# Waits of VectorE and ScalarE: the newest one attached to the instruction that needs it

## The chip, the cores and the metric

The kernel runs on the 8 cores of one Trainium2 chip, all at once, with no traffic between them. Each core takes one prompt stream of 2048 tokens and two sample streams of 32 tokens (64 in all), and the full set of weights. The time is that of the slowest core, in device microseconds: 4251.61 us as the median of 3 runs (4245.36 to 4251.86).

## What is computed

One layer for both groups of tokens, cut from the reference to its flow:

```python
h = _rmsnorm(x, g_mix)
proj = h @ w_in                                      # 2048 columns in, 12296 out
qk_pre, v_m, o_m, if_pre, f_h, i_h, q_h, g_h, gate_a, gate_b = jnp.split(proj, pts, axis=-1)
qk = silu(_causal_conv(qk_pad, w_conv, b_conv))      # width 4, per channel
hm, C1, n1, m1 = _mlstm_chunkwise(q_m, k_m, vm, ig, lf_m, C0, n0, m0)   # 4 heads of 256, a state per stream
hm = _rmsnorm(hm, g_mnorm) * sigmoid(o_m)
oh, S1 = _hgrn2_chunkwise(qh, k_h, vh, lf_h, S0)     # 8 heads of 128, a state per stream
oh = _rmsnorm(oh, g_hnorm) * silu(g_h)
u = sigmoid(gate_a) * (hm @ w_branch_a) + sigmoid(gate_b) * (oh @ w_branch_b)
x = x + u @ w_out
h2 = _rmsnorm(x, g_ffn)
x = x + square(relu(h2 @ w_ff1)) @ w_ff2             # 2048 -> 8192 -> 2048
...
y = _rmsnorm(x, g_final)
```

## The kernel before

A core cuts its prompt into four tiles of 512 tokens, and the 64 sample tokens are a fifth, which rides with the fourth. The weights come as pieces of 1 MB, read from memory as float32 and written as bfloat16 into a ring of six slots (`wslot`), 512 times in all. Dense products go in groups of 16 matmuls through PSUM banks 0 to 3 in turn; a group may start when the one four before it has been read out of its bank by ScalarE or VectorE, and when its weights have landed. Between the dense groups a fixed list of steps deals out the blocks of the two recurrences (128 tokens a block, 32 for a sample stream), the norms and the transposes, which use banks 4 to 7; each engine walks this list in the same order and picks out its own work. Engines meet by counting semaphores: each instruction adds to one, and `Queue.wait_ge` issues a wait ahead of the instruction that needs it, unless that engine has already waited for as high a value. So every instruction of an engine stands behind all earlier waits of that engine.

Of the kernel before, what the change touches and what calls it, by code (L numbers as in the profile page):

```python
# [9 lines left out]
ALU = mybir.AluOpType  # L10
# [41 lines left out]
class Queue:  # L52
# [5 lines left out]
    def wait_ge(self, sem, value):  # L58
        if self.seen.get(sem, 0) < value:
            self.engine.wait_ge(sem, value)  # L60
            self.seen[sem] = value


class Buf:
# [451 lines left out]
def emit(past):  # L516
# [507 lines left out]
                held[5] = (ar, "rs.ln", T.id, b)  # L1024

    def scalar_program():
        act = Queue(nc.scalar)
        A = nc.scalar.activation

        def sigmoid(out, in_, tmp, *name):  # L1030

# [28 lines left out]

        def load(name, out, in_, *key):
            act.wait_ge(*Q[name].last())
            nc.scalar.dma_start(out=out, in_=in_).then_inc(*Q[name](*key))

        def blk_load(name, v, src, T, b):
# [12 lines left out]
        for i_step, s in enumerate(steps):  # L1078
            k = s[0]
            if k == "conv":  # L1080
# [3 lines left out]
                act.wait_ge(*pd.at("mm", g))  # L1084
                if was["pad"]:
                    act.wait_ge(*vd.at("acc", was["pad"]))
                nc.scalar.copy(out=pad[:, :, 3:3 + sl], in_=PSF(bank_of(g), 0, T.n).rearrange("p (a b) -> p a b", a=1 if T.p else 2)).then_inc(*ad("free", g))
                act.wait_ge(*ad.last())
                if was["acc"]:
                    act.wait_ge(*vd.at("silu", was["acc"]))  # L1090
# [9 lines left out]
            elif k == "qh":  # L1100
# [1 line left out]
                st = stage(T, slot[0], BF16, T.NB, 4, T.LB)  # L1102
                act.wait_ge(*pd.at("mm", g))
                staged(slot)
                nc.scalar.copy(out=st[:, :, j, :], in_=PSF(bank_of(g), 0, T.n).rearrange("p (a b) -> p a b", a=T.NB)).then_inc(*ad("free", g))
            elif k == "tok":
                _, T, kind, u, b, g, slot = s
                st = stage(T, slot[0], BF16, T.blocks, 512)
                act.wait_ge(*pd.at("mm", g))
                staged(slot)  # L1110
                nc.scalar.copy(out=st[0:T.rows, b, :], in_=PSF(bank_of(g), 0, 512, T.rows)).then_inc(*ad("free", g))
            elif k == "fh":
                _, T, u, j, g, slot = s
                st = stage(T, slot[0], F32, T.NB, 4, T.LB)
# [151 lines left out]
            elif k == "rm.num":  # L1266
# [3 lines left out]
                act.wait_ge(*pr.at("intra", *t, hp))  # L1270
                if hp:
                    act.wait_ge(*vr.at("num", *t, 0))
                nc.scalar.copy(out=isb[l, :, :], in_=PSF((4, 6)[hp], 0, 512, LB).rearrange("p (a c) -> p a c", a=2)).then_inc(*ar("isb", *t, hp))
            elif k == "rm.den":
                _, T, b = s
                l, t = slice(0, T.LB), (T.id, b)
# [12 lines left out]
            elif k == "rm.state":  # L1289
                _, T, b, hp = s  # L1290
                for h in (2 * hp, 2 * hp + 1):
                    act.wait_ge(*vr.at("C", T.id, b, h))
                    nc.scalar.copy(out=Cbf[:, h, :, :], in_=Cm[:, h, :, :]).then_inc(*ar("Cbf", T.id, b, h))
            elif k == "rm.turn":
                _, T, b = s
                act.wait_ge(*vr.at("n", T.id, b, 3))
                nc.scalar.copy(out=nbf[:], in_=nm[:]).then_inc(*ar("nbf", T.id, b))
            elif k == "C.round":
                _, T, b = s
                act.wait_ge(*Q["Cin"].at(b))  # L1300
                act.wait_ge(*Q["nin"].at(b))
                for h in range(4):
                    nc.scalar.copy(out=Cbf[:, h, :, :], in_=Cm[:, h, :, :]).then_inc(*ar("C.round", T.id, b, h))
                nc.scalar.copy(out=nbf[:], in_=nm[:]).then_inc(*ar("C.round", T.id, b))
            elif k == "S.round":
                _, T, b = s
                act.wait_ge(*Q["Sin"].at(b))
                nc.scalar.copy(out=Sbf[:], in_=Sm[:]).then_inc(*ar("S.round", T.id, b))
            elif k == "rh.decay":
                _, T, b, u, i = s  # L1310
                LB, j0, t = T.LB, 4 * u, (T.id, b, u)
                qhin, iin, fin = rh_in(b, LB)
                k_, a_, w_, e_, qt, kt, qx, kx, khtm, ss, rs = rh_views(LB)
                if i == 0:
                    act.wait_ge(*Q[f"fin{b % 2}"].at(T.id, b))
                    if u:
                        act.wait_ge(*vr.at("kx", T.id, b, 0))
                    for jj in range(4):
                        j = j0 + jj
                        A(out=w_[:, jj, :], in_=fin[:, j, :], func=AF.Ln, scale=oml_t[:, j:j + 1], bias=lb_t[:, j:j + 1]).then_inc(  # L1320
                            *(ar("w.ln", *t) if jj == 3 else ar("w.ln", *t, jj)))
                elif i == 1:
                    act.wait_ge(*vr.at("w.mid", *t))
                    A(out=e_[:], in_=w_[:], func=AF.Exp).then_inc(*ar("e.mid", *t))
                    A(out=w_[:], in_=w_[:], func=AF.Exp, scale=-1.0).then_inc(*ar("w.inv", *t))
                    act.wait_ge(*vr.at("qt", *t))
                    A(out=e_[:], in_=a_[:], func=AF.Exp).then_inc(*ar("e.all", *t))
                else:
                    act.wait_ge(*vr.at("w.end", *t))
                    A(out=w_[:], in_=w_[:], func=AF.Exp, scale=-1.0).then_inc(*ar("w.end", *t))  # L1330
                    A(out=aref[:, 2, :], in_=aref[:, 1, :], func=AF.Exp).then_inc(*ar("aref", *t))
            elif k == "rh.score":
                _, T, b, u = s
                l, t = slice(0, T.LB), (T.id, b, u)
                khtm = rh_views(T.LB)[8]
                act.wait_ge(*pr.at("kxT", *t))
                nc.scalar.copy(out=khtm[l, :, :], in_=PSB(5, 0, 512, T.LB).rearrange("p (a c) -> p a c", a=4)).then_inc(*ar("khtm", *t))
            elif k == "rh.out":
                _, T, b, u = s
                j0, t = 4 * u, (T.id, b, u)  # L1340
                fin = rh_in(b, T.LB)[2]
                e_ = rh_views(T.LB)[3]
                o4 = PSF(6, 0, 512).rearrange("p (a c) -> p a c", a=4)[:, :, 0:T.LB]
                act.wait_ge(*pr.at("o", *t))
                act.wait_ge(*vr.at("kx", *t))
                A(out=e_[:], in_=o4, func=AF.Square).then_inc(*ar("o.sq", *t))
                nc.scalar.copy(out=fin[:, j0:j0 + 4, :], in_=o4).then_inc(*ar("o", *t))
                act.wait_ge(*vr.at("S", *t))
                nc.scalar.copy(out=Sbf[:, j0:j0 + 4, :], in_=Sm[:, j0:j0 + 4, :]).then_inc(*ar("Sbf", *t))
            elif k == "rh.norm":  # L1350
                _, T, b = s
                rs = rh_views(T.LB)[10]
                act.wait_ge(*pr.at("ss", T.id, b))
                A(out=rs[:], in_=PSF(5, 0, T.LB), func=AF.Ln, scale=1.0 / 1024.0, bias=eps_t[:, :]).then_inc(*ar("rs.ln", T.id, b))
                act.wait_ge(*ar.last())
                A(out=rs[:], in_=rs[:], func=AF.Exp, scale=-0.5).then_inc(*ar("rs", T.id, b))

    def vector_program():
        dve = Queue(nc.vector)
        TT = lambda out, in0, in1, op: nc.vector.tensor_tensor(out=out, in0=in0, in1=in1, op=op)  # L1360
        STT = lambda out, in0, scalar, in1, op0, op1: nc.vector.scalar_tensor_tensor(out=out, in0=in0, scalar=scalar, in1=in1, op0=op0, op1=op1)  # L1361
        SCAN = lambda out, d0, d1, init, op0, op1: nc.vector.tensor_tensor_scan(out=out, data0=d0, data1=d1, initial=init, op0=op0, op1=op1)
        COPY = lambda out, in_: nc.vector.tensor_copy(out=out, in_=in_)
        TS1 = lambda out, in0, s1, op0: nc.vector.tensor_scalar(out=out, in0=in0, scalar1=s1, scalar2=None, op0=op0)  # L1364

        def fill(ap, value, *name):
            nc.vector.memset(ap, value).then_inc(*vd(*name))

        for s in steps:
            k = s[0]  # L1370
            if k == "begin":
                dve.wait_ge(*Q["cst"].at("ident"))
                COPY(ident_b[:], cst[:, CO_ID:CO_ID + 128]).then_inc(*vn("ident"))
                nc.vector.memset(eps_t[:], EPS).then_inc(*vn("eps"))
            elif k == "setup":
                fill(hist_p[:], 0.0, "hist")
                fill(ones_f[:], 1.0, "ones_f")
# [13 lines left out]
                COPY(mneg1[:], cst[:, CO_MNEG:CO_MNEG + 128]).then_inc(*vd("setup"))  # L1391
                TT(oml_t[:], par[:, PO_LBL:PO_LBL + 8], par[:, PO_LBL + 8:PO_LBL + 16], ALU.subtract).then_inc(*vd("oml"))
                dve.wait_ge(*ad.at("lb"))
                nc.vector.tensor_scalar(out=oml_t[:], in0=lb_t[:], scalar1=-1.0, scalar2=1.0, op0=ALU.mult, op1=ALU.add).then_inc(*vd("oml2"))
                dve.wait_ge(*vd.last())
                TS1(noml_t[:], oml_t[:], -1.0, ALU.mult).then_inc(*vd("noml"))
            elif k == "zero":
                v = (Cbf, nbf, nm, m_in, Cm, Sbf, Sm, Pt0)[s[1]]
                nc.vector.memset(v[:], 0.0).then_inc(*vr("zero", s[1]))
            elif k == "conv":  # L1400
                _, T, kind, u, j, g, c, cv, place, was = s
                pad, acc, sg, sl = conv_views(T, cv, place)
# [74 lines left out]
            elif k == "last.sum":  # L1477
                _, T, b, place = s
                if place == "end":
                    LB, sc = T.rows, 4 + b if T.p else 13  # L1480
                    dve.wait_ge(*ad.at("sq", T.id, b, 3))
                    nc.vector.tensor_reduce(out=ssq[0:LB, sc:sc + 1], in_=ssq4[0:LB, b if T.p else 4, :], axis=mybir.AxisListType.X,
                                            op=ALU.add).then_inc(*vn("sum", T.id, b))
            elif k == "last.scale":
                _, T, b, place, i, n = s
# [149 lines left out]
            elif k == "rh.out":  # L1635
# [5 lines left out]
                for jj in range(4):  # L1641
# [1 line left out]
                    STT(Sm[:, j, :], Sm[:, j, :], aref[:, 2, jj:jj + 1], PSF(7, jj * 128, 128), ALU.mult, ALU.add).then_inc(  # L1643
                        *(vr("S", *t) if jj == 3 else vr("S", *t, jj)))
                dve.wait_ge(*ar.at("o.sq", *t))
                nc.vector.tensor_reduce(out=ss[:, u, :], in_=e_[:].rearrange("p a b -> p b a"), axis=mybir.AxisListType.X,
                                        op=ALU.add).then_inc(*vr("ss", *t))
            elif k == "rh.norm":
                _, T, b = s
# [299 lines left out]
```

## Time and profile before

| | before |
|---|---|
| median of 3 runs | 4251.61 us |
| the profiled execution | 4251.2 us |
| its span, slowest core | 4250.2 us |
| spans of the 8 cores | 4227.9 to 4250.2 us |
| TensorE matmuls busy | 4033.7 us, 95% of the span, 22402 of them |
| VectorE busy | 1352.2 us, 32%, 2519 instructions |
| ScalarE busy | 1367.7 us, 32%, 2732 instructions |
| memory traffic over the span | 286 GB/s |

A busy engine is one that executes an instruction; a wait issued by itself, like other instructions that only steer, is not counted as busy. The chain of waits is followed back from the last instruction: at each step to what released it, or to the instruction before it on the same engine. In it "issue" is time in which the engine waited for nothing that the profile shows, and a name such as DVEq is the engine's sequencer, the part that takes instructions from the queue. DVE is VectorE, ACT is ScalarE, PE is TensorE.

### The profile page before, as it was taken

How to read it: one execution, taken by the hardware profiler on the slowest of the kernel's cores; microseconds unless marked ns; L12 is line 12 of the kernel's file. 1: busy time of each engine (PE TensorE's matmuls, PEld its weight loads, DVE VectorE, ACT ScalarE, POOL GpSimd, SP SyncE). 2: the span in 40 equal slices, each digit the busy share in tenths (PEclk: the TensorE clock that was granted, in tenths of full speed). 3: DMA queues.
4: the chain of work that ended last, by engine and by line, in shares of the span. 5: the costliest groups of instructions: out<-in, count | busy, mean ns of one | idle time of the engine just before them, and what ended most of it. 6: DMA issues, size and time to landing. Idle time of an engine off the chain costs nothing.

```text
span 4250.2 us, 59678 instructions; the slowest of 8 cores (4227.9 to 4250.2 us)
## 1 busy us (share of the span) xinstructions
PE 4033.7 (95%) x22402; PEld 1938.9 (46%) x22402; DVE 1352.2 (32%) x2519; ACT 1367.7 (32%) x2732; POOL 273.2 (6%) x517
## 2 busy tenths in 40 slices
PE   6989789999999999999999989979999999899999
PEld 3444344444454444444544434444444444444444
DVE  4435353324234432142344322224523312310012
ACT  4445455203333331124333321143434211122212
POOL 0000000000000000000000000000000000000000
PEclk9999899999999999999999999989999999999999
DMA  9998888997888889987888899858898897577775
GB/s 182 194 202 161 187 174 177 203 179 149 163 166 158 152 165 197 161 159 141 164 160 153 157 200 161 161 126 164 161 165 167 189 166 132 112 124 131 123 124 120
DMA packets 125265, 682.87 MB, mean 161 GB/s; under 512 B 15120, under 2 KB 37656, under 8 KB 51000
## 3 DMA queue, kind: packets, MB, share of 16 engines
q0 software_dynamic: 73872, 536.94, 74.3%
q1 hardware_dynamic: 32384, 120.43, 8.3%
q10 hardware_dynamic: 18728, 21.70, 1.9%
q8 instruction: 184, 3.01, 0.3%
q14 instruction: 97, 0.79, 0.1%
HBM read 1157.17 MB, written 58.74 MB: 286 GB/s over the span
## 4 chain that ended last, share of the span: by engine, by line
PE 81%; DMA 9%; ACT 4%; DVE 3%; issue 2%; ACTq 0%; POOL 0%; DVEq 0%; SPq 0%; POOLq 0%
PE psb L800 45%; PE psb L807 31%; DMA wslot<-wu 7%; DMA rr<-qS 1%; DMA iS<-aa 1%; PE psb L914 1%; DVE uh L1361 1%; PE psb L880 1%; DVE Cm L1361 1%; DVE rr L1360 1%; PE psb L831 1%; DMA xt<-xp 1%; ACT rq L1153 1%; ACT rr L1281 0%; DVE rr L1364 0%
## 5 line engine op out<-in xcount | busy, mean ns | idle before, releaser
L800 PE MATMUL psb<-ht,wslot 128*128 128x512 bf16 x4096 | 917.5, 385 | 54.1 <-DMA wslot<-wu 39.4
L800 PE MATMUL psb<-uh,wslot 128*128 128x512 bf16 x4096 | 905.0, 380 | 7.5 <-DVE uh L1360 4.2
L807 PE MATMUL psb<-wslot,aa 128*128 128x512 bf16 x4096 | 900.1, 379 | 1.2 <-ACT rr L1159 1.2
L800 PEld LDWEIGHTS psb<-ht,wslot 128*128 128x128 bf16 x4096 | 402.7, 99 | 548.6 <-issue 91.3
L800 PEld LDWEIGHTS psb<-uh,wslot 128*128 128x128 bf16 x4096 | 396.1, 98 | 475.5 <-issue 16.2
L807 PEld LDWEIGHTS psb<-wslot,aa 128*128 128x128 bf16 x4096 | 395.5, 98 | 470.0 <-issue 6.4
L1360 DVE TENSOR_TENSOR xt<-psb,xt 128x512 f32<-128x512 f32 x320 | 221.1, 691 | 953.3 <-PE psb L807 952.9
L1666 POOL DMA_DIRECT2D wslot<-wu x512 | 272.5, 537 | 3917.2 <-PE psb L800 2371.1
L1153 ACT ACTIVATE rq<-psb 128x512 f32<-128x512 f32 (+1 forms) x320 | 166.7, 521 | 690.2 <-PE psb L800 678.9
L1360 DVE TENSOR_TENSOR rr<-psb,aa 128x512 f32<-128x512 f32 x128 | 88.5, 691 | 521.3 <-PE psb L800 521.3
L1142 ACT ACTIVATE aa<-psb 128x512 f32<-128x512 f32 x128 | 76.4, 597 | 529.9 <-PE psb L800 529.9
L807 PE MATMUL psb<-wslot,uh 128*128 128x512 bf16 x1024 | 227.2, 383 | 9.9 <-DMA wslot<-wu 9.6
L800 PE MATMUL psb<-xt,wslot 128*128 128x512 bf16 x1024 | 234.7, 390 | 0.0
L800 PE MATMUL psb<-hg,wslot 128*128 128x512 bf16 x1024 | 223.6, 379 | 0.0
L1159 ACT ACTIVATE aa<-rq 128x512 bf16<-128x512 f32 x256 | 161.2, 630 | 24.2 <-ACT rq L1153 1.2
L807 PEld LDWEIGHTS psb<-wslot,uh 128*128 128x128 bf16 x1024 | 100.4, 99 | 133.1 <-issue 17.1
L800 PEld LDWEIGHTS psb<-xt,wslot 128*128 128x128 bf16 x1024 | 101.6, 100 | 121.7 <-issue 12.2
L800 PEld LDWEIGHTS psb<-hg,wslot 128*128 128x128 bf16 x1024 | 99.9, 98 | 119.9 <-issue 0.2
L1360 DVE TENSOR_TENSOR rr<-rr 128x512 bf16<-128x512 bf16 (+6 forms) x175 | 102.1, 600 | 96.6 <-ACT rr L1243 49.7
L807 PE MATMUL psb<-wslot,ht 128*128 128x512 bf16 x512 | 116.4, 385 | 6.2 <-DVE ht L1360 4.4
L807 PE MATMUL psb<-wslot,xt 128*128 128x512 bf16 x512 | 120.3, 394 | 0.0
L1361 DVE SCALAR_TENSOR_TENSOR uh<-uh,par 128x512 f32<-128x512 f32 x144 | 108.2, 751 | 26.3 <-ACT uh L1091 15.6
(254 smaller groups left out, 2978.1 us busy)
## 6 DMA issues: line engine op xcount, KB each, us to landing
wslot<-wu POOLq DMA_DIRECT2D x512, 1024.0 KB, 14.8
xt<-xp SPq DMA_DIRECT2D x26, 1024.0 KB, 25.8
yp<-xt SPq DMA_DIRECT2D x12, 1024.0 KB, 13.0
ht<-hS SPq DMA_DIRECT2D x5, 2048.0 KB, 23.2
fS<-aa SPq DMA_DIRECT2D x8, 1024.0 KB, 16.5
rr<-fS ACTq DMA_DIRECT2D x16, 512.0 KB, 15.7
vS<-aa SPq DMA_DIRECT2D x8, 512.0 KB, 12.1
kS<-aa SPq DMA_DIRECT2D x8, 512.0 KB, 13.2
```

Source lines behind the costliest of these rows:

```text
L800: ins = nc.tensor.matmul(out, lhsT=w(kw0 + i, j * 128, (j + 1) * 128), rhs=src[:, :, kc, :] if src.blocked else src[:, kc, 0:n], start=(i ...
L807: ins = nc.tensor.matmul(PSF(bank_of(g), 0, 512, m), lhsT=src[:, b, kc, :] if src.blocked else src[:, kc, b * m:(b + 1) * m], rhs=w(kc, 0, ...
L831: ins = nc.tensor.matmul(out.rearrange("p (a b) -> p a b", a=4) if T.p else out, lhsT=wif[:, kc, gi * 4:gi * 4 + 4], rhs=src[:, :, kc, :] ...
L880: ins = nc.tensor.transpose(out=PSB(bk, c8 * 128, LB), in_=xn[0:LB, (half * 8 + c8) * 128:(half * 8 + c8 + 1) * 128], identity=ident_b[0:L ...
L914: nc.tensor.matmul(PSF(5, h * 128, LB, LB), lhsT=selm[0:4, h, 0:LB], rhs=negM[0:4, b * LB:(b + 1) * LB], start=True, stop=False)
L1142: A(out=sab_of(T)[:, gi * 4 + j, :], in_=PSF(bank_of(g), 0, T.n), func=AF.Sigmoid).then_inc(*ad("free", g))
L1153: A(out=rq[:, 0:T.n], in_=PSF(bank_of(g), 0, T.n), func=AF.Relu).then_inc(*ad("free", g))
L1159: A(out=aT_of(T)[:, i * 4 + j, :], in_=rq[:, 0:T.n], func=AF.Square).then_inc(*ad("a", T.id, part, i * 4 + j))
L1360: TT = lambda out, in0, in1, op: nc.vector.tensor_tensor(out=out, in0=in0, in1=in1, op=op)
L1361: STT = lambda out, in0, scalar, in1, op0, op1: nc.vector.scalar_tensor_tensor(out=out, in0=in0, scalar=scalar, in1=in1, op0=op0, op1=op1)
L1666: nc.gpsimd.dma_start(out=wslot[i][:].rearrange("p a b -> p (a b)"), in_=wu[order[h // 2], :, h % 2 * 4096:(h % 2 + 1) * 4096]).then_inc(* ...
```

## The change

VectorE and ScalarE get a queue that holds back its newest wait. If another wait comes, the one held back is issued by itself, as before, and the newer one is held. If an instruction comes, the wait held back becomes part of that instruction. A DMA issued from ScalarE still has all its waits issued ahead of it. TensorE, GpSimd and SyncE are left as they were, and so are the instructions, their order and the values waited for. All instructions of the two engines are now made through helpers that call `on`; of the many edits of that kind some are shown.

```diff
+class Attached(Queue):
+    def __init__(self, engine):
+        super().__init__(engine)
+        self.newest = None
+
+    def flush(self):
+        if self.newest is not None:
+            self.engine.wait_ge(*self.newest)
+            self.newest = None
+
+    def wait_ge(self, sem, value):
+        if self.seen.get(sem, 0) < value:
+            self.flush()
+            self.newest = sem, value
+            self.seen[sem] = value
+
+    def on(self, instruction):
+        if self.newest is not None:
+            instruction._wait_ge(*self.newest)
+            self.newest = None
+        return instruction
...
     def scalar_program():
-        act = Queue(nc.scalar)
-        A = nc.scalar.activation
+        act = Attached(nc.scalar)
+        A = lambda **form: act.on(nc.scalar.activation(**form))
+        CP = lambda out, in_: act.on(nc.scalar.copy(out=out, in_=in_))
...
         def load(name, out, in_, *key):
             act.wait_ge(*Q[name].last())
+            act.flush()
             nc.scalar.dma_start(out=out, in_=in_).then_inc(*Q[name](*key))
...
                 for h in (2 * hp, 2 * hp + 1):
                     act.wait_ge(*vr.at("C", T.id, b, h))
-                    nc.scalar.copy(out=Cbf[:, h, :, :], in_=Cm[:, h, :, :]).then_inc(*ar("Cbf", T.id, b, h))
+                    CP(out=Cbf[:, h, :, :], in_=Cm[:, h, :, :]).then_inc(*ar("Cbf", T.id, b, h))
...
     def vector_program():
-        dve = Queue(nc.vector)
-        TT = lambda out, in0, in1, op: nc.vector.tensor_tensor(out=out, in0=in0, in1=in1, op=op)
+        dve = Attached(nc.vector)
+        TT = lambda out, in0, in1, op: dve.on(nc.vector.tensor_tensor(out=out, in0=in0, in1=in1, op=op))
...
+        SET = lambda ap, value: dve.on(nc.vector.memset(ap, value))
+        RED = lambda **form: dve.on(nc.vector.tensor_reduce(**form))
+        SS = lambda **form: dve.on(nc.vector.tensor_scalar(**form))
...
```

## Rows read from the trace of the kernel before

**Rows 1.** The page's chain that ended last, shares of the span by engine.
```profile
PE 81%; DMA 9%; ACT 4%; DVE 3%; issue 2%; ACTq 0%; POOL 0%; DVEq 0%; SPq 0%; POOLq 0%
```

**Rows 2.** Waits of TensorE (waited for: us in total, times, longest us).
```profile
PE psb L800 <- DMA wslot<-wu: 39.4, 13, 6.1
...
PE psb L960 <- DVE nm L1361: 12.1, 15, 2.4
```

**Rows 3.** The chain around 1055 us (start us, us, what), in a convolution.
```profile
1054.72 0.82 ACT rr L1091
1055.54 0.03 issue
1055.57 0.02 DVEq L60
1055.59 0.06 issue
1055.64 0.76 DVE rr L1361
```

More of the change, by code:

```diff
@@ L1086, in scalar_program @@
                     act.wait_ge(*vd.at("acc", was["pad"]))
-                nc.scalar.copy(out=pad[:, :, 3:3 + sl], in_=PSF(bank_of(g), 0, T.n).rearrange("p (a b) -> p a b", a=1 if T.p else 2)).then_inc(*ad("free", g))
+                CP(out=pad[:, :, 3:3 + sl], in_=PSF(bank_of(g), 0, T.n).rearrange("p (a b) -> p a b", a=1 if T.p else 2)).then_inc(*ad("free", g))
                 act.wait_ge(*ad.last())
@@ L1104, in scalar_program @@
                 staged(slot)
-                nc.scalar.copy(out=st[:, :, j, :], in_=PSF(bank_of(g), 0, T.n).rearrange("p (a b) -> p a b", a=T.NB)).then_inc(*ad("free", g))
+                CP(out=st[:, :, j, :], in_=PSF(bank_of(g), 0, T.n).rearrange("p (a b) -> p a b", a=T.NB)).then_inc(*ad("free", g))
             elif k == "tok":
@@ L1110, in scalar_program @@
                 staged(slot)
-                nc.scalar.copy(out=st[0:T.rows, b, :], in_=PSF(bank_of(g), 0, 512, T.rows)).then_inc(*ad("free", g))
+                CP(out=st[0:T.rows, b, :], in_=PSF(bank_of(g), 0, 512, T.rows)).then_inc(*ad("free", g))
             elif k == "fh":
@@ L1272, in scalar_program @@
                     act.wait_ge(*vr.at("num", *t, 0))
-                nc.scalar.copy(out=isb[l, :, :], in_=PSF((4, 6)[hp], 0, 512, LB).rearrange("p (a c) -> p a c", a=2)).then_inc(*ar("isb", *t, hp))
+                CP(out=isb[l, :, :], in_=PSF((4, 6)[hp], 0, 512, LB).rearrange("p (a c) -> p a c", a=2)).then_inc(*ar("isb", *t, hp))
             elif k == "rm.den":
@@ L1296, in scalar_program @@
                 act.wait_ge(*vr.at("n", T.id, b, 3))
-                nc.scalar.copy(out=nbf[:], in_=nm[:]).then_inc(*ar("nbf", T.id, b))
+                CP(out=nbf[:], in_=nm[:]).then_inc(*ar("nbf", T.id, b))
             elif k == "C.round":
@@ L1302, in scalar_program @@
                 for h in range(4):
-                    nc.scalar.copy(out=Cbf[:, h, :, :], in_=Cm[:, h, :, :]).then_inc(*ar("C.round", T.id, b, h))
-                nc.scalar.copy(out=nbf[:], in_=nm[:]).then_inc(*ar("C.round", T.id, b))
+                    CP(out=Cbf[:, h, :, :], in_=Cm[:, h, :, :]).then_inc(*ar("C.round", T.id, b, h))
+                CP(out=nbf[:], in_=nm[:]).then_inc(*ar("C.round", T.id, b))
             elif k == "S.round":
@@ L1307, in scalar_program @@
                 act.wait_ge(*Q["Sin"].at(b))
-                nc.scalar.copy(out=Sbf[:], in_=Sm[:]).then_inc(*ar("S.round", T.id, b))
+                CP(out=Sbf[:], in_=Sm[:]).then_inc(*ar("S.round", T.id, b))
             elif k == "rh.decay":
@@ L1336, in scalar_program @@
                 act.wait_ge(*pr.at("kxT", *t))
-                nc.scalar.copy(out=khtm[l, :, :], in_=PSB(5, 0, 512, T.LB).rearrange("p (a c) -> p a c", a=4)).then_inc(*ar("khtm", *t))
+                CP(out=khtm[l, :, :], in_=PSB(5, 0, 512, T.LB).rearrange("p (a c) -> p a c", a=4)).then_inc(*ar("khtm", *t))
             elif k == "rh.out":
@@ L1346, in scalar_program @@
                 A(out=e_[:], in_=o4, func=AF.Square).then_inc(*ar("o.sq", *t))
-                nc.scalar.copy(out=fin[:, j0:j0 + 4, :], in_=o4).then_inc(*ar("o", *t))
+                CP(out=fin[:, j0:j0 + 4, :], in_=o4).then_inc(*ar("o", *t))
                 act.wait_ge(*vr.at("S", *t))
-                nc.scalar.copy(out=Sbf[:, j0:j0 + 4, :], in_=Sm[:, j0:j0 + 4, :]).then_inc(*ar("Sbf", *t))
+                CP(out=Sbf[:, j0:j0 + 4, :], in_=Sm[:, j0:j0 + 4, :]).then_inc(*ar("Sbf", *t))
             elif k == "rh.norm":
@@ L1358, in vector_program @@
     def vector_program():
-        dve = Queue(nc.vector)
-        TT = lambda out, in0, in1, op: nc.vector.tensor_tensor(out=out, in0=in0, in1=in1, op=op)
[L1361 to L1364, printed above, removed]
+        dve = Attached(nc.vector)
+        TT = lambda out, in0, in1, op: dve.on(nc.vector.tensor_tensor(out=out, in0=in0, in1=in1, op=op))
+        STT = lambda out, in0, scalar, in1, op0, op1: dve.on(nc.vector.scalar_tensor_tensor(out=out, in0=in0, scalar=scalar, in1=in1, op0=op0, op1=op1))
+        SCAN = lambda out, d0, d1, init, op0, op1: dve.on(nc.vector.tensor_tensor_scan(out=out, data0=d0, data1=d1, initial=init, op0=op0, op1=op1))
+        COPY = lambda out, in_: dve.on(nc.vector.tensor_copy(out=out, in_=in_))
+        TS1 = lambda out, in0, s1, op0: dve.on(nc.vector.tensor_scalar(out=out, in0=in0, scalar1=s1, scalar2=None, op0=op0))
+        SET = lambda ap, value: dve.on(nc.vector.memset(ap, value))
+        RED = lambda **form: dve.on(nc.vector.tensor_reduce(**form))
+        SS = lambda **form: dve.on(nc.vector.tensor_scalar(**form))
         def fill(ap, value, *name):
-            nc.vector.memset(ap, value).then_inc(*vd(*name))
+            SET(ap, value).then_inc(*vd(*name))
         for s in steps:
@@ L1373, in vector_program @@
                 COPY(ident_b[:], cst[:, CO_ID:CO_ID + 128]).then_inc(*vn("ident"))
-                nc.vector.memset(eps_t[:], EPS).then_inc(*vn("eps"))
+                SET(eps_t[:], EPS).then_inc(*vn("eps"))
             elif k == "setup":
@@ L1393, in vector_program @@
                 dve.wait_ge(*ad.at("lb"))
-                nc.vector.tensor_scalar(out=oml_t[:], in0=lb_t[:], scalar1=-1.0, scalar2=1.0, op0=ALU.mult, op1=ALU.add).then_inc(*vd("oml2"))
+                SS(out=oml_t[:], in0=lb_t[:], scalar1=-1.0, scalar2=1.0, op0=ALU.mult, op1=ALU.add).then_inc(*vd("oml2"))
                 dve.wait_ge(*vd.last())
@@ L1398, in vector_program @@
                 v = (Cbf, nbf, nm, m_in, Cm, Sbf, Sm, Pt0)[s[1]]
-                nc.vector.memset(v[:], 0.0).then_inc(*vr("zero", s[1]))
+                SET(v[:], 0.0).then_inc(*vr("zero", s[1]))
             elif k == "conv":
@@ L1481, in vector_program @@
                     dve.wait_ge(*ad.at("sq", T.id, b, 3))
-                    nc.vector.tensor_reduce(out=ssq[0:LB, sc:sc + 1], in_=ssq4[0:LB, b if T.p else 4, :], axis=mybir.AxisListType.X,
+                    RED(out=ssq[0:LB, sc:sc + 1], in_=ssq4[0:LB, b if T.p else 4, :], axis=mybir.AxisListType.X,
                                             op=ALU.add).then_inc(*vn("sum", T.id, b))
@@ L1645, in vector_program @@
                 dve.wait_ge(*ar.at("o.sq", *t))
-                nc.vector.tensor_reduce(out=ss[:, u, :], in_=e_[:].rearrange("p a b -> p b a"), axis=mybir.AxisListType.X,
+                RED(out=ss[:, u, :], in_=e_[:].rearrange("p a b -> p b a"), axis=mybir.AxisListType.X,
                                         op=ALU.add).then_inc(*vr("ss", *t))
```

## The prediction

> TensorE bounds this kernel: it is busy for 4033.7 us of 4250.2 us, and the matmuls take 81% of the chain that ended last, DMA another 9%. ScalarE and VectorE, where the change acts, hold 4% and 3% of it [rows 1]. They are idle two thirds of the time, so most of their instructions, and with them most of the waits, lie off the path.
>
> The change removes one queued instruction from nearly every step that waits; it moves no work and no order. What one wait costs is seen in the convolution: ScalarE ends at 1055.54, the wait by itself (line 60) ends at 1055.59, and VectorE starts at 1055.64 [rows 3]. So 0.06 us pass behind a wait that is already met. If the wait goes with the instruction, I estimate that 0.03 to 0.05 us of the 0.10 us between the two instructions goes.
>
> The sum: 7% of 4250.2 us is about 300 us of ScalarE and VectorE work in the chain. At some 0.55 us an instruction that is about 550 links (an estimate), and 550 x 0.04 us is 22 us if every link shortens the end. It won't be all: part of the chain runs beside TensorE work that would end barely earlier, and TensorE's idle behind the two engines comes in small pieces, as the 12.1 us in 15 waits at the update of the recurrent state [rows 2]. The weight loads, which already hold TensorE for 39.4 us at one line [rows 2], will take back some of what it gains, as the ring turns no faster. I count half, 11 us.
>
> The strongest way to the other side is that an attached wait saves no time at all, because the release itself and not the wait's own slot fills the 0.10 us, while earlier reads from PSUM move loads into each other; then it ends at 4258 us.
>
> I predict 4240 us, in a range of 4218 to 4256 us. Faster by over 0.2%: 0.56; within 0.2%: 0.35; slower by over 0.2%: 0.09.

## The result

The change made the kernel a little faster. Both medians below stand over all 15 runs; the ratio leaves out the runs in which the cores of a die were disturbed, and so it isn't the quotient of the medians.

| | before | after |
|---|---|---|
| median of 15 runs | 4251.86 us | 4242.61 us |
| ratio of after to before | | 0.9959, 95% interval 0.9943 to 0.9975 |
| the profiled execution | 4251.2 us | 4242.11 us |
| its span, slowest core | 4250.2 us | 4241.1 us |
| median span of its 8 cores | 4240.4 us | 4221.0 us |

Timed again in another set of runs (the fifth experiment below) the ratio was 0.9933, 0.9908 to 0.9958. At a time before of some 4250 us the two ratios stand for 17 us and 28 us.

Of the profile after, these are the lines on the span, the busy times and the instruction queue, and the chain that ended last by engine, which answers to [rows 1].

```profile
span 4241.1 us, 55472 instructions; the slowest of 8 cores (4202.8 to 4241.1 us)
...
PE 4051.7 (96%) x22402; PEld 1942.9 (46%) x22402; DVE 1352.1 (32%) x2519; ACT 1371.2 (32%) x2732; POOL 273.6 (6%) x517
...
PE 86%; DMA 8%; DVE 3%; ACT 2%; issue 1%; POOL 0%; ACTq 0%; SPq 0%; POOLq 0%; DVEq 0%
```

The work is the same: as many instructions count as busy on VectorE and ScalarE, for nearly as long. 59678 - 55472 = 4206 queued instructions are gone; these are the attached waits. The others still stand by themselves. The chain holds more of TensorE and less of ScalarE and "issue". The slowest core of this execution, core 5, had a lower granted clock of TensorE than core 1, and its matmuls were busy for 4051.7 us against 4025.7 us there. The view of all cores shows the two (span and mean granted clock):

```profile
core 1: 4227.4 us, clock 0.981
...
core 5: 4241.1 us, clock 0.974
```

So cores are compared by their median, and the median span is 19 us less.

TensorE's waits, on core 5 of the kernel after, answer to [rows 2] (us in total, times, longest us):

```profile
PE psb L825 <- DMA wslot<-wu: 36.8, 11, 6.8
...
PE psb L985 <- DVE nm L1388: 7.7, 14, 1.6
```

Where TensorE waits for the update of the recurrent state, 12.1 us became 7.7 us. For a sum, all rows of this view in which TensorE waits for one engine were added up on each of the 8 cores, and the median core taken. Left out is one wait for VectorE's residual sums (`xt`), which varies between 2 and 30 us from core to core whatever the kernel. With it counted, the sum for the two engines goes from 141.3 to 117.7 us on the median core, 23.6 us less.

| TensorE waits for, us | before | after |
|---|---|---|
| VectorE | 98.9 | 82.1 |
| ScalarE | 26.3 | 19.0 |
| DMA | 59.2 | 61.0 |

The two engines give back 24.1 us, and 1.8 us of it goes to waits for DMA.

A link is here the step from one instruction to the next, which waits for it. What one link became is seen just ahead of the same update: the chain on core 0 of the kernel before, then on core 1 of the kernel after (start us, us, what).

```profile
2046.38 0.21 ACT sm L1286
2046.60 0.02 issue
2046.62 0.02 ACTq L60
2046.64 0.04 issue
2046.68 0.21 ACT sm L1288
2046.89 0.03 issue
2046.92 0.02 DVEq L60
2046.94 0.05 issue
2046.99 0.16 DVE rr L1364
```

```profile
2031.50 0.21 ACT sm L1053
2031.71 0.02 issue
2031.74 0.22 ACT sm L1053
2031.95 0.03 issue
2031.98 1.14 DVE rr L1391 x4
```

From the first ScalarE instruction to VectorE's it took 0.61 us over two links before and 0.48 us after, 0.065 us less a link; the wait's own piece (line 60) and the 0.04 to 0.05 us behind it are gone. The first link waits for ScalarE's own result, the second is a hand-over between engines; both lose the same. The multiply-adds of [rows 3] give the same number: in the timeline three of them, each waiting for the one before, took 2.46 us before and 2.33 us after, two gaps that lose 0.065 us each (the timeline of VectorE on the slowest core, before and after).

```profile
1059.15 2.46 DVE L1361 SCALAR_TENSOR_TENSOR rr<-rr,par 128x512 f32<-128x512 f32 x3 [0.68 <-ACT rr L1091]
```

```profile
1060.08 2.33 DVE L1388 SCALAR_TENSOR_TENSOR rr<-rr,par 128x512 f32<-128x512 f32 x3 [0.67 <-ACT rr L1053]
```

### The profile page after: what moved, and what is told of

Read it like the earlier page. It is cut to its first block, busy times and chain, and to the rows that moved or that the text cites. A ratio compares the mean times of both kernels' runs of the same rounds, so it can differ in the third digit from the quotient of the medians.

```text
span 4241.1 us, 55472 instructions; the slowest of 8 cores (4202.8 to 4241.1 us)
## 1 busy us (share of the span) xinstructions
PE 4051.7 (96%) x22402; PEld 1942.9 (46%) x22402; DVE 1352.1 (32%) x2519; ACT 1371.2 (32%) x2732; POOL 273.6 (6%) x517
## 4 chain that ended last, share of the span: by engine, by line
PE 86%; DMA 8%; DVE 3%; ACT 2%; issue 1%; POOL 0%; ACTq 0%; SPq 0%; POOLq 0%; DVEq 0%
PE psb L825 49%; PE psb L832 31%; DMA wslot<-wu 5%; DMA iS<-aa 1%; DMA rr<-qS 1%; ACT rr L1053 1%; PE psb L856 1%; DVE rr L1387 1%; PE psb L939 1%; PE psb L905 1%; DMA xt<-xp 1%; DVE Cm L1388 0%; DVE rr L1391 0%; PE psb L968 0%; PE psb L1009 0%
## 5 line engine op out<-in xcount | busy, mean ns | idle before, releaser
L825 PE MATMUL psb<-ht,wslot 128*128 128x512 bf16 x4096 | 931.7, 390 | 47.2 <-DMA wslot<-wu 33.8
L1053 ACT ACTIVATE aa<-psb 128x512 f32<-128x512 f32 x160 | 95.5, 597 | 596.6 <-PE psb L825 576.7
L1053 ACT ACTIVATE rr<-rr 128x512 f32<-128x512 f32 (+9 forms) x317 | 154.0, 504 | 210.1 <-DVE rr L1387 152.1
L1053 ACT ACTIVATE rr<-psb 128x512 f32<-128x512 f32 (+2 forms) x148 | 68.3, 465 | 297.3 <-PE psb L825 214.0
```

The costliest lines, as they stand in the source:

```text
L825: ins = nc.tensor.matmul(out, lhsT=w(kw0 + i, j * 128, (j + 1) * 128), rhs=src[:, :, kc, :] if src.blocked else src[:, kc, 0:n], start=(i ...
L1053: A = lambda **form: act.on(nc.scalar.activation(**form))
```

## The experiments

Theory A is that this shorter link is the whole cause. Rival B is that ScalarE's loads of its function tables (`ACT_TABLE_LOAD` in the traces, 1.28 us each) now run ahead of the wait. Rival C is that fewer queued instructions are cheaper, wherever they stand. The first four runs were timed on one chip, the last two on another, each beside the kernel before. "Idle" below is what TensorE waits for VectorE and ScalarE together, as in the table: 125.2 us before, 101.1 us after. It is read from one execution of each kernel; the kernel before has one trace, from the first set of runs.

### VectorE alone

```diff
-        act = Attached(nc.scalar)
+        act = Apart(nc.scalar)
...
```

`Apart`, a class that this run adds, issues every wait by itself, as the kernel before does.

> Only VectorE's newest wait is attached; ScalarE's waits are all issued by themselves, as before. Theory A (each waiting step on the chains that hold TensorE starts some 0.06 us sooner, so the gain belongs to whichever engine does the waiting there): TensorE's idle behind VectorE shrinks as with the whole change or a little less (from about 112 us to about 102 us), that behind ScalarE stays near 26 us, and the time is 4240 to 4245 us, a ratio of 0.997 to 0.9985 to the kernel before. Rival B (the gain is ScalarE's loads of its function tables, which now run ahead of the wait): nothing is gained here, ratio 0.999 to 1.001. Rival C (there are 4206 fewer instructions for the sequencers to take): about half of the whole gain, as in theory A; this run does not tell A from C.

The ratio is 0.9961 (0.9942 to 0.9981), a larger gain than expected. TensorE waits 91.0 us for VectorE and 25.9 us for ScalarE: the idle falls by 8.3 us, nearly all of it behind VectorE. The waits for DMA are 64.3 us, 5 us more than before. Rival B falls as the whole cause, since no table load is touched here and there is a gain.

### ScalarE alone

```diff
-        dve = Attached(nc.vector)
+        dve = Apart(nc.vector)
...
```

> Only ScalarE's newest wait is attached; VectorE's waits are all issued by themselves, as before. Theory A: TensorE's idle behind ScalarE falls from 26 us to about 20 us, and that behind VectorE by a few us, as VectorE's chains run through ScalarE; the time is 4241 to 4247 us, a ratio of 0.9975 to 0.999. Rival B (table loads ahead of the wait): the whole gain, ratio 0.995 to 0.9965. Rival C (fewer instructions): about half, as in A.

The ratio is 0.9965 (0.9946 to 0.9984), again a larger gain than expected. TensorE waits 20.1 us for ScalarE and 89.3 us for VectorE, 15.8 us less idle. More than half of that lies behind VectorE, whose chains run through ScalarE. The two parts, 8.3 and 15.8 us, add up to the 24.1 us of the whole change. The ratios don't show them as parts: each half reads about 0.9963, and the intervals are too wide to tell a half from the whole. The span of the median core does (the table at the end of this section): 13.8 us less with VectorE alone, 14.1 us less with ScalarE alone, 27.1 us less with both. The waits for DMA rose to 68.4 us here, which takes back some of the gain.

### A spent wait ahead of each attached one

```diff
             self.flush()
-            self.newest = sem, value
+            if self.spent is not None:
+                self.engine.wait_ge(*self.spent)
+            self.newest = self.spent = sem, value
...
```

The spent wait repeats the engine's wait before this one.

> The change as it is, and in addition a wait for a value already reached is issued by itself ahead of every instruction that carries a wait, so the queues hold as many instructions as in the kernel before. Such a wait passes while the engine still executes or while the real wait is still open, so nothing stands between a release and the start. Theory A: the gain stays, 4232 to 4242 us, a ratio of 0.9945 to 0.9975, and the three multiply-adds of a convolution still follow each other in 2.33 us and not 2.46 us. Rival C (the number of queued instructions costs): the gain goes, ratio 0.999 to 1.001. Rival B (table loads): the gain stays.

The ratio is 0.9934 (0.9913 to 0.9955), as good as the whole change's (0.9959 and 0.9933). The first line of its page stands beside a line of the timeline on VectorE:

```profile
span 4233.2 us, 60811 instructions; the slowest of 8 cores (4212.2 to 4233.2 us)
```

```profile
1051.95 2.33 DVE L1390 SCALAR_TENSOR_TENSOR rr<-rr,par 128x512 f32<-128x512 f32 x3 [0.54 <-ACT rr L1055]
```

This kernel queues 60811 instructions, 1133 more than before, and keeps the gain; the multiply-adds take 2.33 us as after the change. So rival C falls: what counts is not how many instructions are queued but what stands between a release and the start. It isn't quite free: the idle is 107.5 us, 6.4 us over the whole change's. The edit does more than the expectation says. It queues 60811 - 55472 = 5339 spent waits, so there is one ahead of each wait and not only of the 4206 attached ones. Where a real wait still stands by itself, the spent one behind it repeats it and stands between the release and the start, as here in the chain on core 0 (line 73 is the real wait, line 80 the spent one); how much of the 6.4 us comes from such places is not shown.

```profile
2047.41 0.02 DVEq L73
2047.43 0.05 issue
2047.48 0.02 DVEq L80
```

### Only waits for an engine's own results

```diff
             self.newest = sem, value
             self.seen[sem] = value
+            if self.own is not None and sem not in self.own:
+                self.flush()
...
+        act.own = (ad.sem, ar.sem, an.sem)
...
+        dve.own = (vd.sem, vr.sem, vn.sem)
```

> A wait is attached only where an engine waits for a semaphore that it counts up itself (its own earlier result); waits for another engine or a DMA are issued by themselves, as before. Theory A, if the own-result links make up most of the chains (sigmoid's three steps, the three multiply-adds of a convolution, the running sums): more than half of the gain, 4239 to 4243 us, ratio 0.9965 to 0.998. Theory A, if it is the hand-over between engines that counts: a quarter of the gain or less, ratio 0.999 to 1.000, and TensorE's idle behind VectorE at the update of the state (12 to 14 us before, 7.7 us after the change) stays at 12 us or more. Rival B: table loads stand before waits for TensorE, so nothing is gained, ratio 0.999 to 1.001.

The ratio is 0.9953 (0.9931 to 0.9975), a larger gain than expected. 59678 - 57854 = 1824 waits are attached, 43% of the 4206, and the idle falls by 15.9 us (89.4 and 19.9 us), 66% of 24.1. At the update of the state the median core waits 9.8 us. So links within an engine carry about two thirds of the gain in idle time, and the hand-overs, by difference, the rest; no run attached the hand-overs alone. The table loads stand behind waits for TensorE again here (the groups of instructions on ScalarE, core 1; behind the second bar stands the idle time ahead of the loads, 52.4 us, and what ended it):

```profile
L1056 ACT ACT_TABLE_LOAD x29 | 37.2, 1283 | 52.4 <-PE psb L827 42.7 <-DVE eps_t L1397 9.0 <-DVE oml_t L1391 0.3
```

With the whole change the same row of core 1 shows that they wait less, 20.2 us:

```profile
L1053 ACT ACT_TABLE_LOAD x29 | 37.2, 1283 | 20.2 <-PE psb L825 11.3 <-DMA xt<-xp 8.4
```

Yet TensorE waits 19.9 us for ScalarE here and 19.0 us there. The loads moved, and it was worth next to nothing.

### The whole change again

> The whole change, timed again beside the kernel before and the next kernel. Theory A (the gain is the shorter step from a release to the start, and the two engines' parts add up): ratio 0.9935 to 0.9965, below the kernel with either engine alone, and TensorE waits near 82 us for VectorE and 19 us for ScalarE (median core, the one wait for the residual sums left out), against 99 and 26 us before. If the parts did not add up (rival: whichever engine is attached, the other or the loads take over), the ratio would be that of one engine alone, 0.996 to 0.9965, or higher.

The ratio is 0.9933 (0.9908 to 0.9958). TensorE waits 82.5 us for VectorE, 19.0 us for ScalarE and 62.5 us for DMA, an idle of 101.5 us. The waits agree with the first trace; the ratio lies lower than the first time, but the two intervals overlap.

### Every wait twice

```diff
+class Twice(Queue):
+    def wait_ge(self, sem, value):
+        if self.seen.get(sem, 0) < value:
+            self.engine.wait_ge(sem, value)
+            self.engine.wait_ge(sem, value)
+            self.seen[sem] = value
...
-        act = Queue(nc.scalar)
+        act = Twice(nc.scalar)
...
-        dve = Queue(nc.vector)
+        dve = Twice(nc.vector)
...
```

> The kernel before, with every wait of VectorE and ScalarE issued twice, one right behind the other; nothing is attached. The second passes at once when the first does, so it adds just one queued instruction between a release and the start. Theory A in its plain form (what the change saves is the time that the wait's own place in the queue takes behind the release): each waiting step grows by as much as the change took away, the three multiply-adds of a convolution take 2.56 to 2.60 us instead of 2.46, TensorE waits some 24 us longer for the two engines, and the ratio is 1.003 to 1.006. Theory A in another form (the place of a wait that is met costs little, and what is saved is the start of the instruction behind it, which cannot be made ready while a wait stands by itself before it): the multiply-adds take 2.48 to 2.52 us, TensorE waits up to 10 us longer, ratio 1.000 to 1.0025.

Two runs count here, too few for an interval: 4290.0 and 4301.4 us against some 4250 us beside them. That is about 1% more, where 0.3 to 0.6% was expected. The profiled execution is read by its cores, whose spans were 4227.9 to 4250.2 us in the kernel before; the first line of its page, TensorE's waits at the update of the state on core 1 (11 to 16 us before, 7.7 us on most cores after the change) and the chain ahead of that update follow.

```profile
span 4300.4 us, 65019 instructions; the slowest of 8 cores (4276.0 to 4300.4 us)
```

```profile
PE psb L968 <- DVE nm L1369: 19.7, 16, 3.6
```

```profile
2072.11 0.21 ACT sm L1294
2072.32 0.02 issue
2072.34 0.02 ACTq L67
2072.36 0.04 issue
2072.40 0.02 ACTq L68
2072.41 0.04 issue
2072.46 0.21 ACT sm L1296
```

The two waits (lines 67 and 68) stand one behind the other, and the link takes 0.35 us, where it took 0.30 us with one wait and 0.24 us with none. In the timeline of VectorE the multiply-adds start 0.92 to 0.93 us apart:

```profile
1038.59 0.75 DVE L1369 SCALAR_TENSOR_TENSOR rr<-rr,par 128x512 f32<-128x512 f32 x1 [0.66 <-ACT rr L1099]
1039.52 0.75 DVE L1369 SCALAR_TENSOR_TENSOR rr<-rr,par 128x512 f32<-128x512 f32 x1 [0.17 <-DVE rr L1369]
```

Three of 0.75 us each in 2.46 us make 0.86 us from start to start before and three in 2.33 us make 0.79 us after. So each wait in the queue adds some 0.05 to 0.07 us to a link, the second like the first: theory A in its plain form. The idle is 160.0 us (122.9 and 37.1), 34.8 us more for 5341 more waits, where 24 us were expected. The span grew by more than that, 48.5 us on the median core of the two traces. TensorE's matmuls account for 12 us of it: they were busy for 4044.9 us on the median core, against 4032.6 us before, at a median granted clock of 0.976 against 0.980.

The six runs side by side. Idle is as above; the span is that of the median core, as the median over the runs behind each ratio (over the two runs where there is no ratio), and its change is taken to the kernel before on the same chip (4247.0 us for the first four, 4238.3 us for the last two).

| kernel | idle, us | median core's span, us | change, us |
|---|---|---|---|
| VectorE alone | 116.9 | 4233.2 | -13.8 |
| ScalarE alone | 109.4 | 4232.9 | -14.1 |
| spent wait ahead | 107.5 | 4222.1 | -24.9 |
| only own results | 109.3 | 4228.1 | -18.9 |
| whole change again | 101.5 | 4211.2 | -27.1 |
| every wait twice | 160.0 | 4284.3 | +46.0 |

The two halves add up to the whole in time too, though not in the proportion of their idle (8.3 and 15.8 us less), which comes from single executions.

## Why the prediction came true, and what in it was off

The prediction was 4240 us, 11 us less than before, for a change that attaches waits to instructions. By the ratios of the timed runs it fell by 17 us in one set of runs and by 28 us in another.

**What bounds the kernel.** The prediction held that TensorE sets the time and that the change can act only where TensorE waits for VectorE or ScalarE. That is right. The busy time of the two engines hardly changed, and TensorE's waits for them fell from 125.2 to 101.1 us on the median core, while the cores' median span fell by 19 us. The main cause of the outcome is this: a wait that stands by itself puts about 0.065 us between a release and the start of the instruction, and attaching it takes that away on every link of the chains that hold TensorE. With every wait issued twice instead, TensorE waited 34.8 us longer than before; with a wait for a value already reached put ahead of every wait of the change, the queues held 1133 more instructions than before and the time still fell as much (a ratio of 0.9934), so the number of queued instructions is not the cause.

**The price of a wait.** The prediction took 0.03 to 0.05 us of the 0.10 us between two instructions, and counted with 0.04. It measured 0.065 us: three multiply-adds in a row went from 2.46 to 2.33 us, and a chain of two links ahead of the state's update from 0.61 to 0.48 us. This term was too small by over a third. The prediction left part of the gap standing behind the wait; in fact both the wait's own 0.02 us and the 0.04 to 0.05 us behind it went.

**The links on the path.** It took the two engines' 7% of the chain, divided by 0.55 us an instruction and got 550 links; it counted 22 us for them and then half of that. Counted in the chain of core 0 before, the two engines hold some 750 instructions of 0.41 us, and some 440 of them stand right behind a wait by itself. So the links were too many and their price too small: 440 x 0.065 us is 29 us and not 22 us. Against 29 us the half comes near the 17 us of the first set of runs and takes off far too much for the 28 us of the second, so the forecast owes some of its nearness to luck. TensorE's waiting fell by 24.1 / 0.065, some 370 links' worth, out of 4206 attached waits: most of them lay off the path, as the prediction held.

Of the two reasons for the half, the first, that part of the chain runs beside work that would end barely earlier, fits 370 links' worth out of 440. The second, that the loads of weights take back some of the gain, is small: the waits for DMA rose from 59.2 to 61.0 us, and to 62.5 us in the second trace. With one engine's waits alone attached they were 64.3 and 68.4 us; but in one execution of the whole change they lie between 52.5 and 71.2 us from core to core, so these rises are not clear of scatter.

**The way to the other side.** The prediction named as the strongest rival that an attached wait saves no time, because the release itself fills the 0.10 us. That was wrong: ahead of the state's update the end of one instruction and the start of the next were 0.08 to 0.10 us apart, and are now 0.02 to 0.03 us apart.

**Which waits.** The prediction didn't ask. With VectorE's waits alone attached, TensorE's waiting fell by 8.3 us, with ScalarE's alone by 15.8 us, together by 24.1. With only the waits of an engine for its own earlier results attached, 1824 of them, it fell by 15.9 us: the steps of one formula on one engine, such as the exponential, logarithm and exponential of a sigmoid, carry about two thirds of the gain. A rival, that ScalarE's loads of its function tables now run ahead of the wait, is not the cause: the gain with VectorE alone (ratio 0.9961) moves no such load, and with waits attached only for own results the loads stand behind TensorE's release again, yet TensorE waits 19.9 us for ScalarE against 19.0 us with the whole change.

What stays open is why a wait for a value already reached, put ahead of every wait, took back 6.4 us of TensorE's waiting, though not measurably of the time: where the wait of the change still stands by itself, the added one lengthens the link, but how much of the 6.4 us that makes is not shown. Open is also how much of the difference between 17 and 28 us is scatter; the two intervals overlap, TensorE's waits were alike in both traces (101.1 and 101.5 us), and by the median core's span the two lie nearer: from 4240.4 us (one execution) to 4217.8 us in the first set, 23 us, and from 4238.3 to 4211.2 us in the second, 27 us.

## What to carry to other kernels

Count the waits that stand by themselves in the chain of waits, on links where the instruction starts as soon as it is released: each such wait was worth about 0.065 us here, while most of the 4206 attached waits gained nothing that TensorE waited for. Attach at least the wait that is met last to its instruction, first of all on chains of short steps within one engine. If a wait must stand by itself, let it be one that is met before the others: 5339 waits for values already reached put back 6.4 us of TensorE's waiting here, where 5341 waits issued a second time, right behind the first, added 34.8 us. An engine that is busy for only 32% of the time can still be where much of TensorE's idle time comes from.

## What the runs showed of the hardware

Of two waits that stand by themselves behind a release, the second added about as much as the first: with none, one and two of them a link between two ScalarE instructions took 0.24, 0.30 and 0.35 us from start to start, and a pair of multiply-adds on VectorE 0.79, 0.86 and 0.93 us.

An attached wait lets what stands ahead of its instruction go on. In the timeline of ScalarE on core 1 a table load waited with its instruction before the change and ran ahead of the wait after it:

```profile
1562.83 1.28 ACT L1134 ACT_TABLE_LOAD   x1 [6.86 <-PE psb L800]
1564.12 0.60 ACT L1134 ACTIVATE rr<-psb 128x512 f32<-128x512 f32 x1
```

```profile
1561.72 1.28 ACT L1053 ACT_TABLE_LOAD   x1
1568.77 0.60 ACT L1053 ACTIVATE rr<-psb 128x512 f32<-128x512 f32 x1 [5.77 <-PE psb L825]
```

Where the wait stood by itself, the load started only after TensorE's release; where it was attached, the load was over 5.77 us before the released instruction started. On page "Advanced Engine Details and Errata", section "Sequencer Loop", the Trainium skill says that the sequencer pushes an engine instruction into a queue for such instructions, and that the instruction waits for its semaphore. The traces fit that: ahead of the state's update the next start came 0.02 to 0.03 us after the end of the instruction waited for with the wait attached, and 0.08 to 0.10 us after it with the wait by itself. How a wait by itself is carried out they don't show.
